# Sparse attention: probabilities left undivided, and outputs multiplied by reciprocal sums that a diagonal matmul spreads along the row

### What is the reference?

```python
rel = jax.nn.relu(jnp.einsum('bqhd,bld->bqhl', q_i, k_i).astype(jnp.float32) * (IDX_DIM ** -0.5))
score = jnp.einsum('bqh,bqhl->bql', w_i.astype(jnp.float32), rel)
_, idx = lax.top_k(score, top_k)
...
logits = jnp.einsum('bqhd,bqkhd->bhqk', q, k_sel).astype(jnp.float32) * (HEAD_DIM ** -0.5)
logits = jnp.where(valid[:, None], logits, -jnp.inf)
p = jax.nn.softmax(logits, axis=-1)
return jnp.einsum('bhqk,bqkhd->bqhd', p.astype(v.dtype), v_sel)
```

### What was edited?

The probabilities stay as the exponentials leave them. GpSimd multiplies the identity with each head's reciprocal sums, which gives a diagonal matrix for each head. TensorE multiplies a matrix of ones with it, so that each channel's row holds the reciprocal sums of all queries, in a second half of the output's PSUM tile. VectorE copies this to SBUF and multiplies the output with it on the way out of PSUM. The transposes wait for the exponentials instead of the scaled probabilities.

```diff
+    shares = [sb(f"shares{b}", [P, 2, P]) for b in range(2)]
+    by_column = [sb(f"by_column{b}", [P, P]) for b in range(2)]
+    ones = sb("ones", [P, HD])
...
-    o = [ctx.enter_context(nc.psum_tensor(f"sp_o{b}", [P, P], F32)) for b in range(2)]
+    o = [ctx.enter_context(nc.psum_tensor(f"sp_o{b}", [P, 2, P], F32)) for b in range(2)]
...
         def _(pool):
             masking[0](pool)
+            pool.memset(ones[:], 1.0).then_inc(ones_made, 1)
+            shared.credit(pool)
+            with pool.Fori(0, PAIRS) as i:
+                for t in range(NT):
+                    r = tile_rows(t)
+                    wait_apart(pool, (parted, i, t), (spread, i, last_user(t, 2, NT)))
+                    for hh in range(2):
+                        ins = pool.tensor_scalar(shares[t % 2][0:r, hh, 0:r], ident[0:r, 0:r], part[t % R][0:r, hh:hh + 1],
+                                                 None, ALU.mult)
+                    ins.then_inc(shared.sem, 1)
...
-                    wait_apart(pe, (shared, i, 2 * t + hh), (turns_out, i, last_user(c, NTB, len(TURNS))))
+                    wait_apart(pe, (powered, i, 2 * t + hh), (turns_out, i, last_user(c, NTB, len(TURNS))))
...
+            def spread_shares(i, t):
+                r = tile_rows(t)
+                wait_apart(pe, (shared, i, t), (o_out, i, last_user(t, 2, NT)))
+                for hh in range(2):
+                    ins = pe.matmul(o[t % 2][half(hh), 1, 0:r], ones[0:r, :], shares[t % 2][0:r, hh, 0:r],
+                                    start=True, stop=True)
+                ins.then_inc(spread.sem, 1)
...
-                        ins = pe.matmul(o[t % 2][half(hh), 0:r], v_rows[0:w, kt, half(hh)],
+                        ins = pe.matmul(o[t % 2][half(hh), 0, 0:r], v_rows[0:w, kt, half(hh)],
...
                     if n >= 3:
+                        spread_shares(i, n - 3)
                         use(i, n - 3)
...
-                    dve.tensor_copy(o_all[:, t * P:t * P + r], o[t % 2][:, 0:r]).then_inc(o_out.sem, 1)
+                    dve.tensor_copy(by_column[t % 2][:, 0:r], o[t % 2][:, 1, 0:r]).then_inc(spread_out.sem, 1)
+                    dve.wait_ge(spread_out.sem, spread_out.at(i, t))
+                    dve.tensor_tensor(o_all[:, t * P:t * P + r], o[t % 2][:, 0, 0:r], by_column[t % 2][:, 0:r],
+                                      ALU.mult).then_inc(o_out.sem, 1)
...
-                        dve.wait_ge(shared.sem, shared.at(i, last_user(2 * t + 1, 2 * R, 2 * NT)))
+                        dve.wait_ge(shared.sem, shared.at(i, last_user(t, R, NT)))
                         dve.reciprocal(part[t % R][0:r, :], total[t % R][0:r, :]).then_inc(parted.sem, 1)
-                        dve.wait_ge(parted.sem, parted.at(i, t))
-                        for hh in range(2):
-                            x = prob[t % R][hh][0:r, 0:w]
-                            dve.tensor_scalar(x, x, part[t % R][0:r, hh:hh + 1], None, ALU.mult).then_inc(shared.sem, 1)
```

More of the change, by code:

```diff
@@ L1246, in sparse @@
     turned = [ctx.enter_context(nc.psum_tensor(f"sp_turned{b}", [P, 4, P], F32)) for b in range(NTB)]
-    o = [ctx.enter_context(nc.psum_tensor(f"sp_o{b}", [P, P], F32)) for b in range(2)]
-    rows_in, v_in = sem("rows_in"), sem("v_in")
+    o = [ctx.enter_context(nc.psum_tensor(f"sp_o{b}", [P, 2, P], F32)) for b in range(2)]
+    rows_in, v_in, ones_made = sem("rows_in"), sem("v_in"), sem("ones_made")
     qk_turned = Steps(sem("qk_turned"), 5)
@@ L1255, in sparse @@
     parted = Steps(sem("parted"), NT)
-    shared = Steps(sem("shared"), 2 * NT)
+    shared = Steps(sem("shared"), NT)
+    spread = Steps(sem("spread"), NT)
+    spread_out = Steps(sem("spread_out"), NT)
     turns = Steps(sem("turns"), len(TURNS))
@@ L1296, in _ @@
             masking[0](pool)
+            pool.memset(ones[:], 1.0).then_inc(ones_made, 1)
[8 more added lines that the diff above has]
+                    ins.then_inc(shared.sem, 1)
         @block.tensor
         def _(pe):
-            for x in (qk_turned, dotted, turns, used):
+            for x in (qk_turned, dotted, turns, spread, used):
                 x.credit(pe)
+            pe.wait_ge(ones_made, 1)
             banks = [x[:] for x in dots] + [turned[0][:].rearrange("p a n -> p (a n)")]
@@ L1396, in _ @@
         def _(dve):
-            for x in (masked, lowest, parted, shared, o_out):
+            for x in (masked, lowest, parted, spread_out, o_out):
                 x.credit(dve)
@@ L1427, in _ @@
                         t = n - 1
-                        r, w = tile_rows(t), key_width(t)
+                        r = tile_rows(t)
                         dve.wait_ge(powered.sem, powered.at(i, 2 * t + 1))
-                        dve.wait_ge(shared.sem, shared.at(i, last_user(2 * t + 1, 2 * R, 2 * NT)))
+                        dve.wait_ge(shared.sem, shared.at(i, last_user(t, R, NT)))
                         dve.reciprocal(part[t % R][0:r, :], total[t % R][0:r, :]).then_inc(parted.sem, 1)
-                        dve.wait_ge(parted.sem, parted.at(i, t))
-                        for hh in range(2):
-                            x = prob[t % R][hh][0:r, 0:w]
-                            dve.tensor_scalar(x, x, part[t % R][0:r, hh:hh + 1], None, ALU.mult).then_inc(shared.sem, 1)
                     if n >= 4:
```

### What does the profiler show before the change?

The page is one execution under the profiler, slowest core; times in us unless marked ns, Lnnn a source line. Parts: engine busy times, 40 slices in busy tenths (PEclk is TensorE's granted clock), DMA queues, the critical chain, the costliest instruction groups (busy, mean ns, idle before and its releaser), DMA issues. The chain is left out here.

```text
span 2669.3 us, 38046 instructions
## 1 busy us (share of the span) xinstructions
PE 2261.4 (85%) x13113; PEld 1821.1 (68%) x13113; DVE 1355.0 (51%) x2450; ACT 805.1 (30%) x1349; POOL 125.5 (5%) x226
## 2 busy tenths in 40 slices
PE   3999999995767877558758879787999999999995
PEld 3898888882334444335535658666999999999995
DVE  4442010001488988977524454224665666655656
ACT  4001121112455655346523332212222222122212
POOL 0000000000112322100000000000000000000000
PEclk7999999997879988879979989897999999999998
DMA  4132322111121010101099972302111110111102
GB/s 172 64 111 80 114 79 93 65 50 40 43 58 35 6 32 17 50 21 49 29 278 375 354 227 79 134 8 72 35 47 47 47 47 28 43 47 47 47 16 82
DMA packets 186869, 218.23 MB, mean 82 GB/s; under 512 B 28892, under 2 KB 120668, under 8 KB 185628
## 3 DMA queue, kind: packets, MB, share of 16 engines
q1 hardware_dynamic: 178452, 213.73, 24.3%
q10 hardware_dynamic: 8072, 3.05, 0.6%
q0 software_dynamic: 256, 0.27, 0.1%
HBM read 180.87 MB, written 36.13 MB: 81 GB/s over the span
## 5 line engine op out<-in xcount | busy, mean ns | idle before, releaser
L2209 PE MATMUL ff_up<-m_hi,ff_up_hi 128*128 128x368 f32 x1056 | 348.3, 330 | 13.7 <-DVE ff_up_lo L2297 13.7
L2320 DVE TENSOR_TENSOR x_all<-x_all,ff_down 128x512 f32<-128x512 f32 x396 | 272.5, 688 | 163.1 <-PE ff_down L2224 158.6
L2210 PE MATMUL ff_up<-m_lo,ff_up_hi 128*128 128x368 f32 x1056 | 348.7, 330 | 0.0
L2211 PE MATMUL ff_up<-m_hi,ff_up_lo 128*128 128x368 f32 x1056 | 348.2, 330 | 0.0
L396 PE MATMUL pr_acc<-pr_w_hi,h_hi 128*128 128x512 f32 (+2 forms) x864 | 323.9, 375 | 11.0 <-DVE pr_w_lo L342 11.0
L398 PE MATMUL pr_acc<-pr_w_hi,h_lo 128*128 128x512 f32 (+2 forms) x864 | 323.5, 374 | 0.0
L397 PE MATMUL pr_acc<-pr_w_lo,h_hi 128*128 128x512 f32 (+2 forms) x864 | 323.5, 374 | 0.0
L804 DVE TENSOR_SCALAR_CACHE_REDUCE masks<-scores,bi_thr 128x384 bf16<-128x384 f32 (+6 forms) x238 | 225.1, 990 | 1.2
L2209 PEld LDWEIGHTS ff_up<-m_hi,ff_up_hi 128*128 128x128 f32 x1056 | 198.8, 188 | 15.0 <-DVE ff_up_lo L2297 14.1
L342 DVE TENSOR_TENSOR pr_w_lo<-w_raw,pr_w_hi 128x2048 fp32r<-128x2048 f32 (+2 forms) x24 | 50.2, 2135 | 295.6 <-ACT pr_w_hi L314 295.6
L2210 PEld LDWEIGHTS ff_up<-m_lo,ff_up_hi 128*128 128x128 f32 x1056 | 198.8, 188 | 0.9
(11 more groups left out here) (275 smaller groups left out, 3567.1 us busy)
## 6 DMA issues: line engine op xcount, KB each, us to landing
out_proj<-pr_staged SPq DMA_DIRECT2D x90, 256.0 KB, 2.0
ff_up_raw<-in_w_up SPq DMA_DIRECT2D x44, 512.0 KB, 4.7
w_raw<-in_w_in SPq DMA_DIRECT2D x10, 2048.0 KB, 8.5
sa_keys<-in_cache_k_a SPq DMA_DIRECT2D x64, 256.0 KB, 4.3
sa_keys<-in_cache_k_b SPq DMA_DIRECT2D x64, 256.0 KB, 7.9
sa_values<-in_cache_v_a SPq DMA_DIRECT2D x64, 256.0 KB, 7.7
sa_values<-in_cache_v_b SPq DMA_DIRECT2D x64, 256.0 KB, 5.2
ff_down_raw<-in_w_down SPq DMA_DIRECT2D x22, 512.0 KB, 3.5
```

Of the source, the lines that this page charges most:

```text
L2209: pe.matmul(up[n][:], w, hi[:, c, at], start=c == 0, stop=False)
L2210: pe.matmul(up[n][:], w, lo[:, c, at], start=False, stop=False)
L2211: ins = pe.matmul(up[n][:], w_rest, hi[:, c, at], start=False, stop=c == KC - 1)
L2320: dve.tensor_tensor(at, at, down[n][:], ALU.add).then_inc(down_added.sem, 1)
```

### How fast was the old version?

| what | value |
|---|---|
| time, median of 3 runs | 2672.58 us |
| profiled execution, its own time | 2671.22 us |
| its span | 2669.3 us |
| TensorE matmul busy | 2261.4 us (85%) |
| VectorE busy | 1355.0 us (51%) |
| ScalarE busy | 805.1 us (30%) |
| GpSimd busy | 125.5 us (5%) |

### What happened to the run time?

Run time stayed within half a per cent, up by 0.36%.

The changed kernel took 2681.68 us (median of 6 runs, 2679.16 to 2687.49) against 2671.98 us before (6 runs, 2670.1 to 2678.6). The ratio is 1.0036, with a 95% interval of 1.0021 to 1.0052: slower, by some 9.7 us, a change to which the prediction had given a chance of 0.26. The profiled execution took 2680.07 us.

What follows compares the result with a forecast made beforehand. The prediction saw VectorE nearly full in a turn's first half and TensorE busier in the second, with little room anywhere. It summed 2672.6 - 14 (VectorE's relief) + 10 (added matmuls) to about 2669 us, range 2657 to 2682.

Steps and rivals of the forecast that it cites:

- The relief of VectorE: Sparse attention loop: VectorE relieved by some 23 us, perhaps 3 us a turn counting; gain put at 14 us over four turns.
- exponentials would start sooner: First half of a turn: earlier exponentials shorten part of the 12.1 us that transposes wait for ScalarE's evacuations.
- The matmuls: Two added TensorE matmuls a tile, 0.22 us, perhaps 0.35 with a semaphore wait: 8 to 13 us for 36 tiles, counted 10.
- some of the matmuls would vanish in waits for ScalarE: On TensorE in the loop: part of the added 8 to 13 us disappears in waits for ScalarE, leaving 10.
- GpSimd off the path: GpSimd's two small products a tile, about 0.4 us each, have two loop steps before TensorE needs them, so shouldn't delay it.
- VectorE's second step: Output evacuation: each of 36 becomes a copy and a dependent multiplication, about 0.3 us more plus a wait, 13 us.
- The way to the other side: Loop: TensorE limits throughout, paying 13 us for matmuls against 5 us gained, 2681 us; slower by over 0.2% had chance 0.26.

### Why was the prediction wrong?

The forecast was 2669 us (2657 to 2682), a small gain; measured were 2681.68 us against 2671.98 us, 9.7 us slower. The time lies at the upper edge of the range, and the direction is the other one.

**The main cause.** The added matmuls cost TensorE more than VectorE's relief gives back, and TensorE's clock falls more often with them. TensorE and its exchange with ScalarE set the pace of this loop, and VectorE only in the first steps of a turn. The added matmuls, put alone into the old kernel, lengthen a turn from 42.56 to 44.59 us, 2.0 us; VectorE's relief (the scalings of the probabilities taken away and nothing put in their place), taken alone, shortens it to 41.2 us, 1.4 us. Together an undisturbed turn grows by 0.6 us, 2.5 us for four. To this the clock adds more: with sixteen turns of the loop in one kernel the turns average 44.82 us after and 42.92 us before, so about 1.3 us a turn more go by TensorE running at 1.2 GHz, some 5 us for four turns by that average. The loop of the profiled execution was 6.7 us longer, 174.7 against 168.0 us. The profiled spans differ by 9.1 us; the other 2.4 us fall on the stages between the loop and the feed-forward part, which the change doesn't touch. Four executions with the spreading matmuls took 504 to 510 us there and four without them 499 to 503 us, but with sixteen turns the kernels without and with them took 503.2 and 504.8 us, and the old kernel with a pause in each of its sixteen turns 504.0 us. In the eight executions with four turns the length goes along with TensorE's time at 1.2 GHz in these stages, from 114 and 117 us in the two shortest to 134 us in the longest; in the three with sixteen turns it does not. So it stays open what these 2.4 us hang on.

**The relief of VectorE, put at 14 us: the step that failed.** The prediction counted half of VectorE's freed time, since VectorE was 18.77 us busy of 20 in the first half of a turn. Its reason was that exponentials would start sooner and so shorten the 12.1 us that transposes wait for ScalarE. That wait is 11.6 us in the changed kernel, and 12.5 us with the relief alone. With the relief alone the loop was 5.3 us shorter, close to the 5.1 us that transposes had waited for scaled probabilities, and not the 14 us. TensorE stood at 17 us of 20 in the same stretch, and the prediction had said so; what VectorE was freed of beyond those waits became idle time of VectorE.

**The matmuls, put at 8 to 13 us, counted as 10: right in size at the full clock.** A tile's matmuls cost about 0.21 us by the timeline, and the 36 tiles 8.1 us by the turns. What the prediction put at nothing is the clock, which added some 5 us. That some of the matmuls would vanish in waits for ScalarE didn't bring anything: with the spreading matmuls moved into these waits the kernel took 2683.08 us, no less.

**GpSimd off the path: right,** though its products take 0.60 us and not 0.4 us; the spreading matmuls waited 0.2 us in all. The Trainium skill, "GPSIMD Engine Reference" (section "4.1 Engine selection"), calls GpSimd about half as fast as VectorE at elementwise work with two inputs, and roughly at line rate with one. This product has one tensor input and a scalar for each partition, and the trace shows the factor of two for it as well: 0.60 us for 128 x 128, against 0.28 us for VectorE's scaling of that shape in the kernel before. If it counts as work with one input, the measurement differs from the page.

**VectorE's second step, put at 13 us of VectorE's time: a little high.** The evacuation went from 9.8 to 19.6 us, off the path: VectorE sat idle 33.1 us before its copies, for TensorE. The matmuls together with this step lengthen a turn from 41.18 us (the relief alone) to 43.18 us, and the matmuls without it from 42.56 to 44.59 us, 2.0 us either way, so the step itself costs nothing that shows.

**The way to the other side, 2681 us, came true in its number and half in its reason.** It had TensorE paying 13 us for 5 us gained. The 5 us were right; the 13 us were 8 us of matmuls, and the rest was the clock, of which the prediction held nothing, and 2.4 us of the stages behind the loop. That the number came out is in part luck.

### What carries over to other kernels?

Where two engines are both nearly full in a stage, moving work from one to the other is worth only the waits that the first one ends last: here the 5.1 us in the row of the transposes, not half of the 23 us that VectorE was to be freed of. After adding work to TensorE, read its granted clock turn by turn, since a stretch at half rate can cost more than the matmuls: the slowest turn took 47.40 us and an undisturbed one 43.20 us, 4.2 us by the clock where a turn's matmuls cost 2.0 us. If a stage is a loop of a few turns, run it many times over in one kernel: sixteen turns gave an average of 1.9 us a turn in the profiled executions, and 1.7 us by the medians of four runs, where one execution of four turns gave a mixture.

### What did the runs show of the hardware?

In the changed kernel with sixteen turns of its loop the clock stayed at 1.2 GHz from the end of one turn into the next, although TensorE counts as busy nearly all the time (the stretch, its length, busy us of TensorE, its weight loads, VectorE, ScalarE and GpSimd, the granted clock, DMA share and GB/s):

```profile
1325.00:1330.00 5.00, 5.00 (x65) 4.56 (x61) 0.87 (x4) 0.00 (x0) 0.00 (x0) 0.51 0.00 0
1330.00:1335.00 5.00, 4.40 (x24) 4.00 (x24) 0.06 (x1) 2.73 (x6) 0.00 (x0) 0.50 0.77 226
1335.00:1340.00 5.00, 5.00 (x20) 1.92 (x16) 3.53 (x18) 3.20 (x13) 1.78 (x4) 0.62 0.92 235
```

The busy share of the records, 5.00 of 5.00 us, doesn't tell whether the clock will be full. The Trainium skill, "Trainium Kernel Development and Optimization" (section "Performance Expectations"), says that matmul busy time is a bad metric of a kernel's distance to its limit; here it also fails to tell the clock.

Which turns are slowed repeats along the loop in a regular pattern: in the changed kernel turns of 44.8, 43.2, 45.1, 47.4, 44.4 and 44.7 us, and the same six again behind them. It is no noise of single executions. The changed kernel's own four turns show the beginning of this row (44.82, 43.18 and 44.87 us from turn two on), and with its loop begun later by a pause of 1.6 us they show the row from its second place on (43.21, 45.23 and 47.25 us). So which turn is slowed seems to go by where the loop lies in time as well; what it meets there is not shown. A pause of 0.6 us in each turn of the kernel before, where five of fifteen turns were slowed without it, slowed every one.
